# Memory keys, memory values and the inner output gate as plain fp32 products in a hybrid RWKV-7 and chunk-attention block

## The chip, the cores and the metric

The kernel runs on the 8 cores of one Trainium2 chip as one program. Each core makes 128 of the 1024 output rows, from its own window of 1024 input rows; no core waits for another. The metric is the device time of one execution in microseconds (us), which is that of the slowest core. Below, mm is a matrix product on TensorE; a kt is one of the 8 slices of 128 that a contraction over 1024 is cut into.

## The reference, cut to what matters

The block has three stages: token mixing, cross-attention into 256 memory rows, and a gated feed-forward net. The change touches the two quantities marked here:

```
proj = rms_norm(x) @ w_in                     # one product, cut into groups
y_a  = rwkv7(r, k, v, zw, za) * g             # zg: 160 columns of proj
g    = sigmoid(shifted(zg)) @ gate_up         # <- zg is "the output gate's inner projection"
y_b  = chunk_attention(q, k, v)
x    = x + rms_norm((sigmoid(ga) * (y_a @ Wa) + sigmoid(gb) * (y_b @ Wb)) @ w_out)
m    = rms_norm(mem, g_mem)                   # 256 rows of 1024
k, v = split(m @ w_kv_mem)                    # <- memory keys and values, 512 columns each
x    = x + rms_norm(attend(h @ w_q, k, v) @ w_o)
x    = x + rms_norm(swiglu(rms_norm(x)))
```

`shifted(z)` mixes each row with the row before it: z + (z of the row before - z) * mix.

## The kernel before, in words

**Two phases.** `mix_phase` does the token mixing and all that depends on the memory rows alone; `tail_phase` does the rest. They use other SBUF tensors in the same space, so the tail starts, its weight loads included, when every engine is through with `mix_phase`.

**How a product is made.** Most products of `mix_phase` are split: a weight and an activation are each cut into a high part (rounded to the fp32r type, `w_hi`, `act_hi`) and a low part (the remainder, `w_lo`, `act_lo`), and `project` (L620 to L622) adds three fp32r mms per kt: high by high, high weight by low activation, low weight by high activation. A weight block of 128 output channels (512 KB) goes through three steps: SyncE loads it into one of two raw places (`w_raw`, L530), ScalarE copies it into one of two `w_hi` places (L865), GpSimd subtracts to make `w_lo` (L548). The raw place is then free for the block two later, and SyncE waits for just that. The blocks in `WHOLE_BLOCKS` (r and aq) skip the split: TensorE multiplies the raw fp32 weight with `h_own`, the unsplit activations of the core's 128 rows and the row before (L667), and SyncE waits until that product is done before it loads the block two later into the raw place. The profile shows an fp32 mm as two MATMUL records.

**What sets the order.** The work is written out by hand as iterations 0 to 9 of 18 slots. In iteration i TensorE projects pair i of heads, makes the scan matrices of pair i-1, and runs the state recurrence of pair i-2: 14 steps `seq1` to `seq14`, each a product of TensorE (L639) and an update on VectorE (L1099). Tables (`PE_MEMORY`, `ACT_MEMORY`, `VEC_MEMORY`) say in which slot each engine does what; each engine works strictly in its own order, with semaphores between. PSUM is dealt out as five places (`PLACES`), and a product waits until the reader of the one before has emptied the place.

**Iteration 8 (`PAIRS`) around the change.** No pair is left to project, so the slots hold the two branch gates `ga` and `gb` (slots 0 to 7, L648) and the memory work. On TensorE, in order:
- slot 8: seq11, `mT0` and `mT1` (L677), the transposes of the normed memory rows into PSUM places X and T;
- slot 9: seq12, `TB` (L741, place X);
- slot 10: seq13, `TQ` (L741, place T), `mk0`, `mk1`;
- slot 11: seq14, `TK` (L741), `mk2`, `mk3`;
- slot 12: yv and Y (L758, L766), `X32`, `mv0`, `mv1`;
- slot 13: `D32`, `mv2`, `mv3`; slot 14: `F`, `ownF`; slot 15: KE, ownK, ownQ, `mV0`; slot 16: QE, H, `mV1`;
- slot 17: `l1`, `l2`, two blocks of the inner gate projection, each followed by a ScalarE copy (L1048), a VectorE shift (L1094) and a sigmoid.

After `mT0` and `mT1` ScalarE makes the high part of the scaled memory rows (L1038, 8 instructions, into columns 0 to 255 of `act_hi`) and VectorE the low part (L1153, 8 instructions); only VectorE's last gives the PSUM place free. Behind them on VectorE come a step of the triangular inverse (`levels`, L1169 and L1171) and then the state update of seq12. The splits of the first two memory blocks (`LATE_SPLITS`) are held back to slot 8: on ScalarE behind `mT1`, on GpSimd as its first work there. Each later split stands on ScalarE behind the copy of a memory product (L1055), so those of l1 and l2 stand behind the copies of mv2 and mv3 and ahead of the `D32` copy (L918), for which `F` waits.

**Iteration 9** has left only seq1 to seq14 and the 16 halves of the attention branch's projection (`wb`, L654) in turn. Its 8 weight units are loaded by SyncE behind the last block (L516), into buffers that are free by then (`b_homes`).

Of the kernel before, what the change touches and what calls it, by code (L numbers as in the profile page):

```python
# [24 lines left out]
F32 = mybir.dt.float32  # L25
# [59 lines left out]
WHOLE_BLOCKS = ("r", "aq")  # L85
# [45 lines left out]
LATE_SPLITS = [SPLIT_BLOCKS.index((name, PAIRS)) for name in ("mk0", "mk1")]  # L131
# [202 lines left out]
ACT_MEMORY = {0: ["load"], 2: ["squares"], 3: ["root_of_mean"], 4: ["ga"], 5: ["scaled"], 8: ["gb", "mT0", "mT1", "splits"], 10: ["mk0", "mk1"], 11: ["mk2", "mk3"], 12: ["mv0", "mv1"], 13: ["mv2", "mv3"], 15: ["mV0"], 16: ["mV1"], 17: ["l1", "l2"]}  # L334
# [5 lines left out]
VEC_MEMORY = {3: ["mean"], 4: ["factor"], 8: ["mT0", "mT1"], 17: ["l1", "l2"]}  # L340
# [13 lines left out]
def mix_phase(e, mix):  # L354
# [73 lines left out]
    mem_in, m_sq, m_ms, m_root, m_rs, m_xn, m_hi = e.sem("mem_in", "m_sq", "m_ms", "m_root", "m_rs", "m_xn", "m_high")  # L428
# [55 lines left out]
    b_homes = [vz[:], L[:], bt[:], kq[:], kt_[:], flat(bias[:]), flat(A_lane[:]), kz[:]]  # L484
# [10 lines left out]
    def _(sp):  # L495
# [43 lines left out]
    def _(pool):  # L539
# [10 lines left out]
        def split_after(name, i):  # L550

            n = split_of(name, i) + SPLITS
            if n not in LATE_SPLITS:
                split(n)
# [36 lines left out]
        for i in range(ITERATIONS):  # L591
            for slot in range(SLOTS):
                if i < PAIRS:
                    for name in POOL_NEXT.get(slot, ()):
                        next_pair(name, i)
                if (i, slot) == (PAIRS, 8):
                    for n in LATE_SPLITS:
                        split(n)
                for name in steps_at(i, slot):
                    product, _, last = product_of(name)  # L600
                    if last and product in SPLIT_NAMES and product != "ak":
                        split_after(product, i)
                if slot == 13 and i < PAIRS:
                    split_after("ak", i)

    @block.tensor
    def _(pe):
# [23 lines left out]
        def step(name, i):  # L631
# [30 lines left out]
            elif name in ("r", "aq"):  # L662
                pe.wait_ge(own_made, 1)
                w = loaded(pe, name, i)
                tokens = slice(0, P + 1) if name == "r" else slice(1, P + 1)
# [5 lines left out]
            elif name in ("l1", "l2"):  # L671
                project(name, i, range(KT), [slice(SEQ - RECENT, SEQ)])
# [6 lines left out]
            elif name[:2] in ("mk", "mv"):  # L679
# [3 lines left out]
                project(name, i, range(KT), [mem_cols])  # L683
# [170 lines left out]
    def _(act):  # L854
# [12 lines left out]
        def split_after(name, i):  # L867

            n = split_of(name, i) + SPLITS
            if n not in LATE_SPLITS:  # L870
                split(n)
# [137 lines left out]
        def memory(name, i):  # L1009
# [17 lines left out]
            elif name == "splits":  # L1027
                for n in LATE_SPLITS:
                    split(n)
# [4 lines left out]
            elif name in ("mT0", "mT1"):  # L1034
                filled_with(act, name, i)
                for k in range(4):
                    kt = 4 * part + k
                    done = go(e.hi[:, kt, mem_cols], two_of(name)[:, k * MEM:(k + 1) * MEM], ACT.Copy, scale=e.par[:, Q_MEM + kt:Q_MEM + kt + 1])  # L1038
                done.then_inc(m_hi, 1)
# [6 lines left out]
            elif name in ("l1", "l2"):  # L1046
                filled_with(act, name, i)
                go(e.sgate[:, part - 1], one_of(name)[:, P:2 * P], ACT.Copy, scale=om[:, Q_LORA + part:Q_LORA + part + 1]).then_inc(scaled, 1)  # L1048
# [30 lines left out]
    def _(vec):  # L1079
# [11 lines left out]
        def shift_own(dst, mix_, name, i):  # L1091
            vec.wait_ge(scaled, scaled_to(name, i))
            first = 0 if name == "r" else P - 1
            stt(out=dst, in0=one_of(name)[:, first:first + P], scalar=mix_, in1=dst, op0=ALU.mult, op1=ALU.add).then_inc(emptied[ONE], 1)  # L1094
# [46 lines left out]
        def memory(name, i):  # L1141
# [7 lines left out]
            elif name in ("mT0", "mT1"):  # L1149
                vec.wait_ge(m_hi, part + 1)  # L1150
                for k in range(4):
                    kt = 4 * part + k
                    done = stt(out=e.lo[:, kt, mem_cols], in0=two_of(name)[:, k * MEM:(k + 1) * MEM], scalar=e.par[:, Q_MEM + kt:Q_MEM + kt + 1],  # L1153
                               in1=e.hi[:, kt, mem_cols].bitcast(F32), op0=ALU.mult, op1=ALU.subtract)
                done.then_inc(emptied[PLACES[name][0]], 1)
# [659 lines left out]
```

## Time and profile before

| | |
|---|---|
| median of 3 runs | 992.59 us (988.45 to 993.21) |
| the profiled execution | 987.41 us |
| its span on the slowest core, core 7 | 985.6 us |
| spans of the 8 cores | 969.9 to 985.6 us |
| PE busy | 855.8 us (87%) |
| DVE, ACT, POOL busy | 544.6, 453.6, 231.8 us |
| mean DMA rate | 119 GB/s |

PE is TensorE, DVE VectorE, ACT ScalarE, POOL GpSimd, SP SyncE. Times in the views are from the first instruction of the core; PEclk is the clock that was granted to TensorE as a share of 2.4 GHz (0.50 is 1.2 GHz). A piece of the timeline is one or more instructions of one line: start, length to the end of the last, and in brackets the idle time before it and the work whose end closed it. `mix_phase` runs to about 755 us, the tail from there to the end.

### The profile page before, as it was taken

Reading aid. Unit: us, or ns where it says so; the run is one execution under the profiler, and the core shown is the slowest. Engines: PE = TensorE matmul, PEld = TensorE weight load, DVE = VectorE, ACT = ScalarE, POOL = GpSimd, SP = SyncE. Lnnn points to the kernel's source line nnn. Section 1 sums busy time; section 2 is a strip of 40 time slices with the busy share of each in tenths; the row PEclk is TensorE's granted clock in tenths of the full one; section 3 lists DMA queues with packets and bytes.
Section 4 is the critical chain, followed back from the end, with each engine's and each line's share of the span. In section 5 each row is a group of like instructions: output and inputs, shape, how many; then the busy total and the mean of one; then the engine's idle time right before and its main releaser. Section 6 shows DMA issues by size and latency. Waiting matters only on the chain. (4 is left out here: it accounts for less than half of the span.)

```text
span 985.6 us, 20192 instructions; the slowest of 8 cores (969.9 to 985.6 us)
## 1 busy us (share of the span) xinstructions
PE 855.8 (87%) x8590; PEld 673.9 (68%) x8590; DVE 544.6 (55%) x1074; ACT 453.6 (46%) x669; POOL 231.8 (24%) x106
## 2 busy tenths in 40 slices
PE   2799899899899899989989989997886685679976
PEld 2578688679578669759758868645762364379965
DVE  3411774574764664754665565445224474169866
ACT  5335463453452454435345345254411254268764
POOL 0215408007106204404403503402600100000000
PEclk9799999899999999989999999997999597779989
DMA  7312313102202202212212112562532992269993
GB/s 238 122 62 79 114 35 99 65 25 89 86 25 84 75 24 83 79 32 77 71 52 76 45 49 77 178 179 73 172 130 88 303 333 74 60 187 329 326 337 118
DMA packets 37801, 117.05 MB, mean 119 GB/s; under 512 B 4016, under 2 KB 5056, under 8 KB 37584
## 3 DMA queue, kind: packets, MB, share of 16 engines
q1 hardware_dynamic: 31360, 101.07, 31.8%
q10 hardware_dynamic: 6352, 14.69, 4.8%
q8 instruction: 69, 1.13, 0.5%
q14 instruction: 20, 0.16, 0.1%
HBM read 115.17 MB, written 5.82 MB: 123 GB/s over the span
## 5 line engine op out<-in xcount | busy, mean ns | idle before, releaser
L620 PE MATMUL banks<-act_hi,w_hi 128*128 128x512 f32 (+2 forms) x608 | 229.3, 377 | 8.9 <-PEq L230 6.7
L621 PE MATMUL banks<-act_lo,w_hi 128*128 128x512 f32 (+2 forms) x608 | 211.2, 347 | 0.0
L622 PE MATMUL banks<-act_hi,w_lo 128*128 128x512 f32 (+2 forms) x608 | 210.9, 347 | 0.0
L548 POOL TENSOR_TENSOR w_lo<-w_raw,w_hi 128x1024 fp32r<-128x1024 f32 x41 | 97.9, 2389 | 350.5 <-ACT w_hi L865 350.5
L620 PEld LDWEIGHTS banks<-act_hi,w_hi 128*128 128x128 f32 x608 | 116.5, 192 | 42.4 <-issue 19.8
L622 PEld LDWEIGHTS banks<-act_hi,w_lo 128*128 128x128 f32 x608 | 116.6, 192 | 12.4
L621 PEld LDWEIGHTS banks<-act_lo,w_hi 128*128 128x128 f32 x608 | 117.0, 192 | 10.3 <-issue 1.9
L1584 DVE TENSOR_TENSOR tail_w_low<-tail_w_ring,tail_w_high 128x704 fp32r<-128x704 f32 (+1 forms) x106 | 107.1, 1023 | 29.5 <-ACT tail_w_high L1483 24.6
L1483 ACT ACTIVATE tail_w_high<-tail_w_ring 128x704 fp32r<-128x704 f32 (+1 forms) x106 | 95.4, 900 | 48.5 <-PE banks L1382 30.3
L1169 DVE TENSOR_TENSOR lane_products<-a_lanes,inverse_lanes 128x126 f32<-128x126 f32 (+22 forms) x248 | 82.4, 332 | 6.2
L1099 DVE SCALAR_TENSOR_TENSOR state<-banks,chunk_decay,chunk_add 128x64 f32<-128x64 f32 x112 | 31.6, 282 | 96.6 <-PE banks L639 96.4
L1171 DVE TENSOR_TENSOR inverse_lanes<-inverse_lanes,lane_products 128x126 f32<-128x126 f32 (+22 forms) x248 | 65.7, 265 | 8.5
L1380 PE MATMUL banks<-tail_w_high,tail_act_high 128*128 128x352 f32 (+1 forms) x168 | 62.0, 369 | 6.0 <-DVE tail_act_low L1597 4.9
L639 PEld LDWEIGHTS banks<-state,chunk_map 64*64 64x64 f32 x416 | 20.5, 133 | 67.1 <-DVE state L1099 36.7
L1209 DVE TENSOR_TENSOR kt_tok<-kt_tok,banks 128x1024 f32<-128x1024 f32 x8 | 9.8, 1221 | 92.9 <-PE banks L639 92.9
L1381 PE MATMUL banks<-tail_w_high,tail_act_low 128*128 128x352 f32 (+1 forms) x168 | 59.4, 354 | 0.0
L1382 PE MATMUL banks<-tail_w_low,tail_act_high 128*128 128x352 f32 (+1 forms) x168 | 59.3, 353 | 0.0
L639 PE MATMUL banks<-state,chunk_map 64*64 64x64 f32 x416 | 34.9, 245 | 23.0 <-DVE state L1099 23.0
L865 ACT ACTIVATE w_hi<-w_raw 128x1024 fp32r<-128x1024 f32 x41 | 43.4, 1062 | 6.7 <-DMA w_raw<-in_wblocks 6.4
L569 POOL TENSOR_TENSOR bt<-gates,mem_v 128x1024 f32<-128x1024 f32 x8 | 19.3, 2409 | 105.9 <-DVE gates L1139 105.9
L1380 PEld LDWEIGHTS banks<-tail_w_high,tail_act_high 128*128 128x128 f32 x168 | 33.6, 200 | 11.4 <-DVE tail_act_low L1597 6.1
L1381 PEld LDWEIGHTS banks<-tail_w_high,tail_act_low 128*128 128x128 f32 x168 | 34.0, 202 | 1.8
(282 smaller groups left out, 1503.4 us busy)
## 6 DMA issues: line engine op xcount, KB each, us to landing
w_raw<-in_wblocks SPq DMA_DIRECT2D x59, 512.0 KB, 3.7
tail_w_ring<-in_units SPq DMA_DIRECT2D x46, 512.0 KB, 10.2
tail_w_ring<-in_ffn_units SPq DMA_DIRECT2D x64, 352.0 KB, 7.2
bias_scratch<-ext_scratch SPq DMA_DIRECT2D x8, 640.0 KB
bias<-bias_scratch ACTq DMA_DIRECT2D x8, 640.0 KB, 4.2
x_tok<-in_x_win SPq DMA_DIRECT2D x8, 512.0 KB, 11.5
w_raw<-in_mix_units SPq DMA_DIRECT2D x8, 512.0 KB, 4.4
tail_gain_rows<-in_g_rows ACTq DMA_DIRECT2D x7, 512.0 KB, 12.1
```

Source lines behind the costliest of these rows:

```text
L548: tt(wlo[:, n % SPLITS], loaded(pool, *SPLIT_BLOCKS[n]), whi[:, n % SPLITS].bitcast(F32), ALU.subtract).then_inc(w_lo, 1)
L620: mm(to, whi[:, s, kt], e.hi[:, kt, cols], start=kt == 0, stop=False)
L621: mm(to, whi[:, s, kt], e.lo[:, kt, cols], start=False, stop=False)
L622: last = mm(to, wlo[:, s, kt], e.hi[:, kt, cols], start=False, stop=kt == KT - 1)
L639: one = lambda n: mm(*n, start=True, stop=True, skip_group_check=True)
L1169: tt(W, each(A_lane[:, s, s + 1:], pairs), row, ALU.mult).then_inc(inv, 1)
L1171: tt(T_lane[:, s + 1:, 0:pairs], T_lane[:, s + 1:, 0:pairs], W, ALU.subtract).then_inc(inv, 1)
L1380: mm(to, hi, w_high, start=kt == first, stop=False)
L1381: mm(to, lo, w_high, start=False, stop=False)
L1382: last = mm(to, hi, w_low, start=False, stop=kt == last_kt)
L1483: go(whi[:, k % SPLIT_RING, 0:width_of(u)], ring[:, u % RING, 0:width_of(u)], ACT.Copy).then_inc(w_hi, 1)
L1584: tt(wlo[:, k % SPLIT_RING, part], ring[:, u % RING, part], whi[:, k % SPLIT_RING, part].bitcast(F32), ALU.subtract).then_inc(w_lo, 1)
```

## The change

Ten products are made as r and aq are: the four blocks of memory keys, the four of memory values, and l1 and l2. Their weights stay raw, and their activations unsplit: the scaled memory rows are kept in fp32 in two free buffers (`vz` and `bias`, named `mem_T`), and l1 and l2 read `h_own`, which holds 129 rows where before they took 256 columns. VectorE's low parts go, and ScalarE's copy gives the PSUM place free. The buffers of the `wb` units are put in another order, with one wait more on SyncE.

```diff
-WHOLE_BLOCKS = ("r", "aq")
+WHOLE_BLOCKS = ("r", "aq") + tuple(f"{name}{h}" for name in ("mk", "mv") for h in range(4)) + ("l1", "l2")
-LATE_SPLITS = [SPLIT_BLOCKS.index((name, PAIRS)) for name in ("mk0", "mk1")]
-ACT_MEMORY = {..., 8: ["gb", "mT0", "mT1", "splits"], ...
+ACT_MEMORY = {..., 8: ["gb", "mT0", "mT1"], ...
-VEC_MEMORY = {3: ["mean"], 4: ["factor"], 8: ["mT0", "mT1"], 17: ["l1", "l2"]}
+VEC_MEMORY = {3: ["mean"], 4: ["factor"], 17: ["l1", "l2"]}
...
-    b_homes = [vz[:], L[:], bt[:], kq[:], kt_[:], flat(bias[:]), flat(A_lane[:]), kz[:]]
+    mem_T = [ap.rearrange("p (k t) -> p k t", t=MEM) for ap in (vz[:], flat(bias[:]))]
+    b_homes = [L[:], bt[:], kq[:], kt_[:], flat(A_lane[:]), vz[:], flat(bias[:]), kz[:]]
...
-            elif n == B_UNITS - 2:
+            elif n == B_UNITS - 4:
                 sp.wait_ge(inv, INVERSE_OPS * PAIRS)
+            elif n == B_UNITS - 3:
+                product_done(sp, f"mv{MH - 1}", PAIRS)
...                                                   # GpSimd, slot 8
-                if (i, slot) == (PAIRS, 8):
-                    for n in LATE_SPLITS:
-                        split(n)
...                                                   # TensorE
-            elif name in ("r", "aq"):
+            elif name in ("r", "aq", "l1", "l2"):
                 pe.wait_ge(own_made, 1)
                 w = loaded(pe, name, i)
-                tokens = slice(0, P + 1) if name == "r" else slice(1, P + 1)
+                tokens = slice(1, P + 1) if name == "aq" else slice(0, P + 1)
...
-            elif name in ("l1", "l2"):
-                project(name, i, range(KT), [slice(SEQ - RECENT, SEQ)])
...
                 taken_out(pe, "mT0", i)
                 taken_out(pe, "mT1", i)
-                project(name, i, range(KT), [mem_cols])
+                w = loaded(pe, name, i)
+                for kt in range(KT):
+                    last = mm(banks[0][:, mem_cols], w[:, kt], mem_T[kt // 4][:, kt % 4], start=kt == 0, stop=kt == KT - 1)
+                last.then_inc(done, 1)
...                                                   # ScalarE
-                    done = go(e.hi[:, kt, mem_cols], two_of(name)[:, k * MEM:(k + 1) * MEM], ACT.Copy, scale=...)
-                done.then_inc(m_hi, 1)
+                    done = go(mem_T[part][:, k], two_of(name)[:, k * MEM:(k + 1) * MEM], ACT.Copy, scale=...)
+                done.then_inc(emptied[PLACES[name][0]], 1)
...
-                if name[:2] != "mV":
-                    split_after(name, i)
...                                                   # VectorE
-            elif name in ("mT0", "mT1"):
-                vec.wait_ge(m_hi, part + 1)
-                for k in range(4):
-                    kt = 4 * part + k
-                    done = stt(out=e.lo[:, kt, mem_cols], in0=two_of(name)[:, k * MEM:(k + 1) * MEM], scalar=...,
-                               in1=e.hi[:, kt, mem_cols].bitcast(F32), op0=ALU.mult, op1=ALU.subtract)
-                done.then_inc(emptied[PLACES[name][0]], 1)
```

## Rows read from the trace of the kernel before

**Rows 1.** Span and mean granted clock of the slowest core.

```profile
core 7: 985.6 us, clock 0.935
```

**Rows 2.** Busy time by stretch: window, length, engines busy, PEclk, DMA share, GB/s.

```profile
671.00:681.00 10.00, 3.67 (x27) 2.97 (x25) 9.26 (x20) 4.70 (x9) 4.67 (x2) 0.65 0.27 82
681.00:688.40 7.40, 7.40 (x52) 7.27 (x52) 1.72 (x10) 2.36 (x3) 1.42 (x1) 0.78 0.08 33
714.90:722.20 7.30, 6.21 (x145) 6.04 (x145) 0.28 (x1) 1.19 (x2) 1.15 (x1) 0.77 0.93 345
733.70:754.80 21.10, 21.03 (x106) 7.98 (x104) 4.32 (x15) 0.68 (x2) 0.00 (x0) 1.00 0.00 1
```

**Rows 3.** Timeline of TensorE, 671 to 735 us: start, length, work, idle before.

```profile
671.05 0.33 PE L639 MATMUL banks<-state,chunk_map 64*64 64x64 f32 x4
673.18 1.25 PE L741 MATMUL banks<-consts,bt 128*128 128x128 f32 x8 [1.80 <-DVE act_lo L1153]
678.97 0.48 PE L639 MATMUL banks<-state,chunk_map 64*64 64x64 f32 x4 [4.53 <-DVE state L1099]
680.99 0.56 PE L620 MATMUL banks<-act_hi,w_hi 128*128 128x256 f32 x1
...
688.34 0.33 PE L639 MATMUL banks<-state,chunk_map 64*64 64x64 f32 x4
689.51 0.35 PE L620 MATMUL banks<-act_hi,w_hi 128*128 128x256 f32 x1
...
695.44 0.45 PE L758 MATMUL banks<-v_own,own_v_rows 64*64 64x64 f32 x8
...
714.94 3.54 PE L639 MATMUL banks<-probs,inverse 64*64 64x64 f32 x59 [4.47 <-issue]
...
730.73 0.38 PE L620 MATMUL banks<-act_hi,w_hi 128*128 128x256 f32 x1 [0.85 <-DVE sig_gate L1094]
...
733.71 1.88 PE L654 MATMUL banks<-v_cm,att_out 128*128 128x512 f32 x4
```

**Rows 4.** Timeline of VectorE, 671 to 679 us.

```profile
671.47 3.23 DVE L1153 SCALAR_TENSOR_TENSOR act_lo<-banks,par,act_hi 128x256 fp32r<-128x256 f32 x8 [2.60 <-ACT act_hi L1038]
674.61 1.78 DVE L1169 TENSOR_TENSOR lane_products<-a_lanes,inverse_lanes 128x108 f32<-128x108 f32 x1
676.43 2.29 DVE L1171 TENSOR_TENSOR inverse_lanes<-inverse_lanes,lane_products 128x108 f32<-128x108 f32 x1
```

**Rows 5.** Timeline of GpSimd, 672 to 690 us.

```profile
673.92 4.67 POOL L548 TENSOR_TENSOR w_lo<-w_raw,w_hi 128x1024 fp32r<-128x1024 f32 x2 [47.36 <-ACT w_hi L865]
```

**Rows 6.** Timeline of ScalarE, 669 to 715 us.

```profile
669.86 3.04 ACT L1038 ACTIVATE act_hi<-banks,par 128x256 fp32r<-128x256 f32 x8
...
711.13 0.37 ACT L1055 ACTIVATE k_cm<-banks 128x256 f32<-128x256 f32 x1
712.56 1.06 ACT L865 ACTIVATE w_hi<-w_raw 128x1024 fp32r<-128x1024 f32 x1 [1.07 <-DMA w_raw<-in_wblocks]
713.65 1.19 ACT L918 ACTIVATE inverse<-banks 32x512 f32<-32x512 f32 x2
```

**Rows 7.** TensorE elsewhere: `r`, a `ga` half pair, `F` in iteration 7, a tail product.

```profile
605.02 1.95 PE L667 MATMUL banks<-h_own,w_raw 128*128 128x129 f32 x16
613.89 2.02 PE L639 MATMUL banks<-probs,inverse 64*64 64x64 f32 x59
627.46 3.70 PE L648 MATMUL banks<-w_raw,h_own 128*128 128x512 f32 x8
834.38 3.67 PE L1427 MATMUL banks<-mem_k,tail_cross_q_T 128*128 128x256 f32 x8 [0.69 <-ACT tail_cross_q_T L1537]
```

**Rows 8.** Loads of SyncE: blocks landing from 660 us, a `wb` unit, the tail's first.

```profile
DMA to landing us min/median/max: 3.5/3.7/5.7
...
a_lanes<-in_mix_units SPq DMA_DIRECT2D x1, 512.0 KB, 11.9
...
755.44 4.77 SPq L1354 DMA_DIRECT2D tail_w_ring<-in_units  x8
```

More of the change, by code:

```diff
@@ L333 @@
 ACT_FIRST = {**ACT_NEXT, 4: ["l0"], 5: [], 6: ["up0", "sq"], 7: ["up1", "v"], 8: [], 9: ["exps", "root"]}
-ACT_MEMORY = {0: ["load"], 2: ["squares"], 3: ["root_of_mean"], 4: ["ga"], 5: ["scaled"], 8: ["gb", "mT0", "mT1", "splits"], 10: ["mk0", "mk1"], 11: ["mk2", "mk3"], 12: ["mv0", "mv1"], 13: ["mv2", "mv3"], 15: ["mV0"], 16: ["mV1"], 17: ["l1", "l2"]}
+ACT_MEMORY = {0: ["load"], 2: ["squares"], 3: ["root_of_mean"], 4: ["ga"], 5: ["scaled"], 8: ["gb", "mT0", "mT1"], 10: ["mk0", "mk1"], 11: ["mk2", "mk3"], 12: ["mv0", "mv1"], 13: ["mv2", "mv3"], 15: ["mV0"], 16: ["mV1"], 17: ["l1", "l2"]}
 VEC_SCAN = {0: ["rk"], 1: ["A"], 2: ["B"], 7: ["own"], 11: ["blocks"], 12: ["X32"], 15: ["KE", "ownK", "ownQ"], 16: ["QE", "H"]}
@@ L550, in split_after @@
         def split_after(name, i):
-            n = split_of(name, i) + SPLITS
-            if n not in LATE_SPLITS:
-                split(n)
+            split(split_of(name, i) + SPLITS)
         def next_pair(name, i):
@@ L595, in _ @@
                         next_pair(name, i)
-                if (i, slot) == (PAIRS, 8):
-                    for n in LATE_SPLITS:
-                        split(n)
                 for name in steps_at(i, slot):
@@ L867, in split_after @@
         def split_after(name, i):
-            n = split_of(name, i) + SPLITS
-            if n not in LATE_SPLITS:
-                split(n)
+            split(split_of(name, i) + SPLITS)
         def load_lora_up(i):
@@ L1026, in memory @@
                 go(mem_st[:, 2:4], mem_st[:, 0:2], ACT.Sqrt).then_inc(m_root, 1)
-            elif name == "splits":
-                for n in LATE_SPLITS:
-                    split(n)
             elif name == "scaled":
@@ L1037, in memory @@
                     kt = 4 * part + k
-                    done = go(e.hi[:, kt, mem_cols], two_of(name)[:, k * MEM:(k + 1) * MEM], ACT.Copy, scale=e.par[:, Q_MEM + kt:Q_MEM + kt + 1])
-                done.then_inc(m_hi, 1)
+                    done = go(mem_T[part][:, k], two_of(name)[:, k * MEM:(k + 1) * MEM], ACT.Copy, scale=e.par[:, Q_MEM + kt:Q_MEM + kt + 1])
+                done.then_inc(emptied[PLACES[name][0]], 1)
             elif name in ("ga", "gb"):
@@ L1047, in memory @@
                 filled_with(act, name, i)
-                go(e.sgate[:, part - 1], one_of(name)[:, P:2 * P], ACT.Copy, scale=om[:, Q_LORA + part:Q_LORA + part + 1]).then_inc(scaled, 1)
+                go(e.sgate[:, part - 1], one_of(name)[:, 1:P + 1], ACT.Copy, scale=om[:, Q_LORA + part:Q_LORA + part + 1]).then_inc(scaled, 1)
                 taken_out(act, name, i)
@@ L1092, in shift_own @@
             vec.wait_ge(scaled, scaled_to(name, i))
-            first = 0 if name == "r" else P - 1
-            stt(out=dst, in0=one_of(name)[:, first:first + P], scalar=mix_, in1=dst, op0=ALU.mult, op1=ALU.add).then_inc(emptied[ONE], 1)
+            stt(out=dst, in0=one_of(name)[:, 0:P], scalar=mix_, in1=dst, op0=ALU.mult, op1=ALU.add).then_inc(emptied[ONE], 1)
         def state(name, i):
```

3 lines of the change are left out of this document (1 added, 2 removed).

## The prediction
> **What bounds the kernel now**
>
> First the spans: the slowest core takes 985.6 us [rows 1], the profiled execution 987.41 us, so 1.8 us lie around the span. Then the timeline of TensorE where the changed products stand, 671 to 735 us, and beside it those of VectorE, ScalarE and GpSimd. The chain of waits that ended last goes back through the tail to its start, which follows the end of `mix_phase`; the tail's first weight load is issued at 755.44 us [rows 8], and nothing of the tail is loaded sooner. So what ends `mix_phase` earlier moves the tail as a whole. From the first `wb` half on, TensorE is busy 21.03 of 21.10 us at full clock [rows 2]; the change does not touch that stretch. The question is how much earlier the first `wb` half (733.71 us, the start of iteration 9) can start, counted from seq12 at 671.05 us, up to which nothing changes [rows 3].
>
> Between the two the reader should see three things. TensorE stands still for 1.80, 4.53 and 4.47 us [rows 3]. Its clock is at half (1.2 GHz) behind each of the long pauses: the clock column has 0.65, 0.78 and 0.77, and `F` takes 3.54 us where the same work takes 2.02 us an iteration before [rows 2, 3, 7]. And all three pauses come from the splitting, not from the mms: VectorE works 3.23 us on low parts ahead of the inverse step and of the update of seq12 [rows 4]; the two instructions of that step take 1.78 and 2.29 us for 108 elements while GpSimd makes `w_lo` for 4.67 us [rows 4, 5]; and the last pause is ScalarE, which holds the `D32` copy behind a split that waits for a weight block [rows 6].
>
> **The change part by part, sum from 671.05 us**
>
> *Up to mk0.* TB needs place X, which ScalarE now gives free: half of the 8 copies that start at 669.86 us and take 3.04 us are done at 671.4 us, all at 672.9 us [rows 6]; fp32 output instead of fp32r I take at no other price. The low parts (3.23 us) and the late splits are gone, so the inverse step and the update of seq12 no longer hold up seq13. TB and seq13 are through by 672.7 us (seq14 with TK, the same kind of work, takes 688.34 to 689.51 us, 1.17 us [rows 3]); TQ starts when the copies end, at 673.0 us, and mk0 0.9 us later, at 673.9 us. mk0 starts at 680.99 us now [rows 3]: **-7.1 us**. Bounds: no wait for the copies at all gives 671.05 + 2 x 1.17 = 673.4 us (-7.6); TQ at half clock (seq13 and TQ take 678.97 to 680.99 us now, 2.02 for 1.17 at full clock) gives -6.2.
>
> *The eight memory products.* A pair of split products takes 689.51 to 695.44 us, 5.93 us at full clock, and there are four; the first pair took 680.99 to 688.34, 7.35 us, since the clock was still at half for part of it [rows 2, 3]. An fp32 mm of 256 columns is two records. The nearest rows: 8 records of that very shape take 3.67 us in the tail at half clock, so 0.229 each at full; 8 records of 512 columns take 3.70 us, half of that per record is 0.231; 16 records of 129 columns take 1.95 us, 0.122 each, or 0.242 scaled to 256 columns [rows 7]. With 16 records a product and the drain of the last counted once, I take 0.228 and 3.65 us a product (bounds 3.55 and 3.87). Four pairs cost 29.2 us where they cost 7.35 + 3 x 5.93 = 25.1: **+4.1 us** (bounds +3.3 and +5.8). So the mms themselves get dearer, by 5.5 us at equal clock; 1.4 us of it comes back because the clock has no reason to fall ahead of mk0.
>
> FP8 and Floating Point Precision (the Trainium skill, section TensorE Precision Notes) counts a true fp32 product as four passes; against three reduced ones that gives, as an estimate, 4/3 of 2.97 = 3.95 us a product and a sum 2.4 us smaller. The rows of the shape itself lie below that, and I go by them.
>
> *Their weight blocks.* A raw place is now free only when its product is done. The block for mk2 is issued at the end of mk0 and needed after mk1, seq14 and TK: 3.65 + 1.17 = 4.8 us later; mk3 has TK and mk2, the same 4.8; the later ones have at least as much, as yv, Y and X32 or D32 stand between the pairs. Landing takes 3.5 to 5.7 us, 3.7 in the median [rows 8], and the eight loads of `wb` units that share the queues come behind. I take **0**; at worst 5.7 for all, 0.9 + 0.1 us ahead of three pairs: +3.0. The moved buffers cost nothing: the `wb` units are issued behind l2's block from about 707 us as now, the slowest lands in 11.9 us [rows 8], and wb0 is wanted at 724 us, the later units 1.3 us apart and more. ScalarE's and GpSimd's splits (8 each) stood beside TensorE except for the pause below. If that cover failed, a late `wb` unit would hold TensorE for what it is late.
>
> *The pause ahead of F.* ScalarE's order is copy of mv3, split of l2, two `D32` copies. The split waits for its block until 712.56 us and takes 1.06 us [rows 6]. Without it the pause is the mv3 copy 0.37, `D32` 1.19 and a hand-over of 0.1: 1.7 us instead of 4.47: **-2.8 us**. What is late next is ScalarE's own copying, and no transfer.
>
> *F.* Full clock: 2.02 instead of 3.54 us: **-1.5 us** (0 if 1.7 us of pause are enough to bring the clock down).
>
> *l1 and l2.* l2 holds TensorE 730.73 to 733.71, 2.98 us; the r product with 129 columns takes 1.95 us with its drain, 1.88 to the next start [rows 3, 7]. Twice: **-2.2 us**. The 0.85 us between them (ScalarE, VectorE) stays.
>
> Sum: -7.1 + 4.1 + 0 - 2.8 - 1.5 - 2.2 = **-9.5 us**. On the profiled execution's own time that is 987.4 - 9.5 = 977.9 us. The median of the runs is 992.59 us, 5.2 above that one execution, so I lay the same difference on the median: **983.1 us**. The check at 733.71: wb0 should start near 724.2 us.
>
> **The rivals**
>
> *The clock stays down (chance 0.12).* For: after a pause of only 1.80 us TB already took 1.25 us and the stretch had 0.65 [rows 2, 3], and there will still be two waits of some tenths and one of 1.7 us. Against: between 671 and 674 us TensorE would have pauses of 0.5 us together, where now it has 1.80 and then 4.53. If the half clock lasted over 10 us as now (about 674 to 684 us), the denser products lose 5 us and F its 1.5: -9.5 + 6.5 = -3.0, 989.6 us.
>
> *Weight blocks come late: slower (chance 0.05).* Place: TensorE ahead of mk2, mv0 and mv2, and nowhere else. With a landing time T each of the three waits is T - 4.7 us; the gain is gone when T = 4.7 + 9.5 / 3 = 7.9 us. The split ring had a block loaded as soon as the copy of its forerunner was made, and this cover is what the change gives up. For: units that share the queues take up to 11.9 us, at which the sum is -9.5 + 3 x 7.2 = +12, 1004.7 us. Against: no block of this stretch took over 5.7 [rows 8], and here each is alone on the queues.
> TensorE: Matmul & The Clock Gate (the Trainium skill, HAM oscillation) says that a product which waits for a load in each step also finds its clock throttled each time. By that rule this rival decides sooner, as the half-clock price comes on top of each wait: an `F`-like 1.5 us each, from T = 6.4 us on.
>
> *Nothing to be seen (chance 0.08).* The end of `mix_phase` moves but the time does not: the tail is bound by its loads and a core that comes earlier meets the others' traffic. For: core times differ by their tails too. Against: all cores run the same code and move alike, and the tail's loads are issued by its own start [rows 8]. Time: 990 to 993 us.
>
> The forecast has the remaining 0.75, with a range of its own of -7 to -11.5 us (from the bounds above, not all at once): 981 to 985.6 us. The runs before scatter over 4.8 us, which widens both ends.
>
> **How the numbers follow**
>
> I call a difference of over 0.5% (5 us) a change, which is about what a measurement of this kernel can tell from none. Faster: the forecast, 0.75, and 0.07 for rivals that take only part: 0.82. Within: most of the clock case and of the no-change case, 0.13. Slower: 0.05. The range of 8 in 10 is the forecast's with the scatter, and up to the clock case: 977 to 989.5 us.
>
> **What would show it**
>
> - VectorE: no `act_lo`; the inverse step behind seq11's update at some 0.3 us an instruction, seq13 with no wait on VectorE; mk0 near 673.9 us.
> - Each memory product 16 records, 3.6 to 3.7 us; PEclk 1.00 from 671 to 700 us.
> - Blocks in `w_raw` landing in 3.5 to 4 us, no TensorE wait for them.
> - F after a pause of 1.7 us and 2.0 us long; l1 and l2 at 1.9 us; wb0 near 724 us; the tail's first load near 746 us, and everything behind as far apart as before.
> - Wrong if records of 256 columns take over 0.25 us, if a pause with a DMA as its releaser stands ahead of mk2, mv0 or mv2, or if the stretch of iteration 9 has got longer.

## The result and the profile after

The changed kernel takes 988.12 us (median of 20 runs) where the kernel before takes 992.39 (20 runs beside them). The ratio is 0.9949, with a 95% interval of 0.9928 to 0.9969: 5.1 us less, 3.1 to 7.1. The forecast was 9.5 us less. (Undisturbed runs alone are compared; in the profiled execution of after two of the eight cores ran at a lower clock in their tails, so whole spans don't compare and the length of the changed stage does.)

The timeline of TensorE on core 7 of the changed kernel (start in us, duration, work, idle time before it and its releaser). seq12 (669.05) stands 2.00 us sooner than in the execution of before, so 2.00 is to be added for a comparison with [rows 3]:

```profile
669.05 0.33 PE L636 MATMUL banks<-state,chunk_map 64*64 64x64 f32 x4
669.48 1.09 PE L739 MATMUL banks<-consts,bt 128*128 128x128 f32 x8
670.50 0.33 PE L636 MATMUL banks<-state,chunk_map 64*64 64x64 f32 x4
670.94 1.09 PE L739 MATMUL banks<-consts,kq 128*128 128x128 f32 x8
...
671.87 1.89 PE L680 MATMUL banks<-v_cm,w_raw 128*128 128x256 f32 x8
...
673.60 1.89 PE L680 MATMUL banks<-bias,w_raw 128*128 128x256 f32 x8
675.32 1.89 PE L680 MATMUL banks<-v_cm,w_raw 128*128 128x256 f32 x8
...
706.13 1.99 PE L636 MATMUL banks<-probs,inverse 64*64 64x64 f32 x59 [1.74 <-issue]
...
713.91 0.27 PE L636 MATMUL banks<-v_tok,kt_tok 64*64 64x64 f32 x1
713.92 0.28 PE L636 MATMUL banks<-f_rows,kq_tok 64*64 64x64 f32 x3
714.02 0.29 PE L636 MATMUL banks<-v_tok,kt_tok 64*64 64x64 f32 x5
717.26 1.77 PE L636 MATMUL banks<-v_tok,kt_tok 64*64 64x64 f32 x54 [2.94 <-issue]
...
720.76 3.81 PE L664 MATMUL banks<-h_own,w_raw 128*128 128x129 f32 x16 [0.69 <-ACT mem_v L1048]
725.41 3.81 PE L664 MATMUL banks<-h_own,w_raw 128*128 128x129 f32 x16 [0.84 <-DVE sig_gate L1084]
729.01 2.19 PE L651 MATMUL banks<-decay,att_out 128*128 128x512 f32 x4
```

Down to `F` nearly all is as forecast: no wait at TB, seq13, TQ or mk0, memory products without a gap, a shorter pause ahead of `F`, and `F` at full clock. Then comes something that before does not have. `H` is 30 mms, 60 MATMUL records; six records in, TensorE stands for 2.94 us with no semaphore to name, and from there `H`, `l1` and `l2` run at half clock. (Below, a record is one MATMUL record: an fp32 mm has two, an fp32r mm or a transpose one.) The windows of the same core say it in the clock (window, length, engines busy, PEclk, DMA share, GB/s):

```profile
673.00:704.40 31.40, 31.32 (x280) 26.60 (x278) 5.52 (x10) 4.08 (x10) 0.00 (x0) 1.00 0.38 118
706.00:715.00 9.00, 6.56 (x214) 6.01 (x214) 2.38 (x4) 1.82 (x4) 0.00 (x0) 1.00 0.98 271
717.00:729.00 12.00, 10.21 (x90) 9.40 (x91) 1.57 (x2) 1.27 (x3) 0.00 (x0) 0.50 0.40 131
```

1.00 up to 715 us, then, behind the pause, 0.50, where [rows 2] had 0.65 and 0.78 in the first half of the stage. The DMA share is 0.98 in the stretch in which the pause begins. Every core has it, always with 54 records of `H` left: 3.49, 1.02, 1.30, 1.58, 2.96, 1.38, 2.94 and 2.94 us on cores 0 to 7. On core 1 it is the shortest, and the clock holds:

```profile
712.37 1.04 PE L636 MATMUL banks<-v_tok,kt_tok 64*64 64x64 f32 x54 [1.02 <-issue]
...
714.69 2.05 PE L664 MATMUL banks<-h_own,w_raw 128*128 128x129 f32 x16 [0.69 <-ACT mem_v L1048]
717.59 2.05 PE L664 MATMUL banks<-h_own,w_raw 128*128 128x129 f32 x16 [0.84 <-DVE sig_gate L1084]
```

What is in flight then: SyncE's queue on core 7 has issued seven unit loads of 512 KB back to back (start, duration of the issue):

```profile
704.80 0.43 SPq L518 DMA_DIRECT2D decay<-in_mix_units  x1
...
708.43 0.65 SPq L518 DMA_DIRECT2D bias<-in_mix_units  x1
```

and in the half microsecond 714.5 to 715, inside the pause, the DMA view of core 7 has, beside unit data, one packet of a queue of another kind (packets, MB, share of 16 engines):

```profile
q1 hardware_dynamic: 29, 0.12, 61.6%
q8 instruction: 1, 0.02, 12.4%
```

Over the whole span that queue moves few packets, after and before:

```profile
q8 instruction: 68, 1.11, 0.5%
```
```profile
q8 instruction: 69, 1.13, 0.5%
```

1.13 MB / 69 = 16.4 KB a packet. The whole program of before has some 17,200 TensorE records, 249 to a packet. So theory A: TensorE reaches the end of the instructions that it holds, and the next packet of them stands behind the burst of unit loads. Its rival, theory B: the pause belongs to `H` itself or to the dense run of short instructions, whatever the loads do.

All runs are read by one table: per core, the time from the first memory transpose (mT0) to the first `mV`, from there to the first `wb`, and to the end of iteration 9; means over the eight cores in us, with the range of the middle column. From the first `wb` to the end of iteration 9 it is 21.3 us in the mean, 21.5 in after and in the run with 80 more transposes.

```
kernel                        mT to mV   mV to wb (cores)    mT to end of it. 9   time ratio to before
before                        52.0       11.6                84.8                 1
after                         45.2       14.7 (10.6-17.6)    81.4                 0.9949
units 2 to 7 held behind H    45.3        9.5                76.1                 0.9884
units spread                  45.7        9.3                76.3                 0.9880
spread, units loaded twice    45.6       13.5                80.5                 0.9956
l1 and l2 alone               49.5       11.4 (9.3-14.0)     82.2                 0.9961
l1 and l2 alone, spread       50.5        9.3                81.1                 0.9960
before, spread                53.8       11.4                86.5                 0.9995
before, late splits wait      50.2       11.4                82.9                 1.0022
before, no low memory parts   49.1       11.3                81.7                 (1 execution)
16 transposes more            47.2       11.8 (10.7-15.0)    80.4                 (1 execution)
80 transposes more            55.3       15.3 (13.9-17.6)    92.1                 (1 execution)
```

### The profile page after: what moved, and what is told of

Read it like the earlier page. It is cut to its first block and busy times, and to the rows that moved or that the text cites. A ratio compares the mean times of both kernels' runs of the same rounds, so it can differ in the third digit from the quotient of the medians.

```text
span 988.5 us, 19984 instructions; the slowest of 8 cores (964.3 to 988.5 us)
## 1 busy us (share of the span) xinstructions
PE 873.3 (88%) x8510; PEld 687.7 (70%) x8510; DVE 538.8 (55%) x1066; ACT 443.0 (45%) x659; POOL 208.1 (21%) x96
## 3 DMA queue, kind: packets, MB, share of 16 engines
q8 instruction: 68, 1.11, 0.5%
## 5 line engine op out<-in xcount | busy, mean ns | idle before, releaser
L617 PE MATMUL banks<-act_hi,w_hi 128*128 128x512 f32 (+1 forms) x528 | 205.6, 389 | 7.3 <-PEq L229 6.8
L618 PE MATMUL banks<-act_lo,w_hi 128*128 128x512 f32 (+1 forms) x528 | 188.0, 356 | 0.0
L619 PE MATMUL banks<-act_hi,w_lo 128*128 128x512 f32 (+1 forms) x528 | 187.5, 355 | 0.0
L550 POOL TENSOR_TENSOR w_lo<-w_raw,w_hi 128x1024 fp32r<-128x1024 f32 x31 | 74.2, 2394 | 281.8 <-ACT w_hi L863 281.7
L617 PEld LDWEIGHTS banks<-act_hi,w_hi 128*128 128x128 f32 x528 | 100.5, 190 | 40.3 <-issue 19.8
L619 PEld LDWEIGHTS banks<-act_hi,w_lo 128*128 128x128 f32 x528 | 100.7, 191 | 12.4
L618 PEld LDWEIGHTS banks<-act_lo,w_hi 128*128 128x128 f32 x528 | 101.1, 192 | 10.3 <-issue 1.9
L1364 PE MATMUL banks<-tail_w_high,tail_act_low 128*128 128x352 f32 (+1 forms) x168 | 64.6, 384 | 0.0
L1365 PE MATMUL banks<-tail_w_low,tail_act_high 128*128 128x352 f32 (+1 forms) x168 | 64.4, 383 | 0.0
L664 PE MATMUL banks<-h_own,w_raw 128*128 128x129 f32 (+1 forms) x288 | 39.6, 295 | 2.4 <-DVE sig_gate L1084 1.7
```

The costliest lines, as they stand in the source:

```text
L550: tt(wlo[:, n % SPLITS], loaded(pool, *SPLIT_BLOCKS[n]), whi[:, n % SPLITS].bitcast(F32), ALU.subtract).then_inc(w_lo, 1)
L617: mm(to, whi[:, s, kt], e.hi[:, kt, cols], start=kt == 0, stop=False)
L618: mm(to, whi[:, s, kt], e.lo[:, kt, cols], start=False, stop=False)
L619: last = mm(to, wlo[:, s, kt], e.hi[:, kt, cols], start=False, stop=kt == KT - 1)
L1364: mm(to, lo, w_high, start=False, stop=False)
L1365: last = mm(to, hi, w_low, start=False, stop=kt == last_kt)
```

## The experiments

**1. Hold the burst** (the changed kernel with five of seven units loaded behind `H`).

```diff
             if n == 0:
                 product_done(sp, "TK", PAIRS)
+            elif n == 2:
+                product_done(sp, "H", PAIRS)
```

> The changed kernel with one more wait on SyncE: the wb units 2 to 7 are issued only when product H is done; units 0 and 1 as before. In the changed kernel TensorE stands still for 1.0 to 3.5 us in the middle of H (54 of its 60 records left), on all eight cores, with no semaphore there. Theory A (TensorE's own instructions are fetched from memory and the fetch lies behind the seven unit loads that are issued 705 to 709 us): the pause goes, H takes 1.1 us, l1 and l2 take 2.05 us instead of up to 3.81, and from mT0 to the end of iteration 9 every core takes 76 to 77 us (changed kernel 77.1 to 84.3); time 983 to 985 us where before has 992. Theory B (the fetch can't keep up with a dense stream of short instructions, whatever the loads do): pause and half clock stay, time as changed, 987 to 989 us.

Measured: 980.05 us, ratio 0.9884 [0.9864, 0.9903]: 11.5 us less than before, faster than both kernels and than the 983 to 985 us expected. The timeline of core 7, the lines with idle time ahead of `wb`:

```profile
711.71 1.08 PE L638 MATMUL banks<-f_rows,kq_tok 64*64 64x64 f32 x57 [0.58 <-DVE own_v_rows L1197]
715.07 2.05 PE L666 MATMUL banks<-h_own,w_raw 128*128 128x129 f32 x16 [0.69 <-ACT mem_v L1050]
717.97 2.05 PE L666 MATMUL banks<-h_own,w_raw 128*128 128x129 f32 x16 [0.84 <-DVE sig_gate L1086]
```

No pause in `H`, l1 and l2 at 2.05 us. Two cores keep a rest of 0.49 and 0.20 us, with 54 records left again. The loads are the cause, not the products.

**2. Spread the same loads** over the stage, one unit behind each of five weight blocks, with no unit loaded later than in the changed kernel. (Units 0 to 3 wait for `mT1`, `TB`, `TQ` and `TK`, which use their buffers.)

```diff
+SPREAD = ("mk2", "mk3", "mv0", "mv1", "mv2")
...
+            if BLOCK_ORDER[b][0] in SPREAD:
+                load_b_unit(SPREAD.index(BLOCK_ORDER[b][0]))
...
-        for n in range(B_UNITS):
+        for n in range(len(SPREAD), B_UNITS):
```

> The changed kernel with wb units 0 to 4 loaded one at a time behind the blocks mk2, mk3, mv0, mv1 and mv2, so that only three units are left behind l2's block. Theory A: as with the held units, no pause in H or one well under 1 us, 76 to 77 us from mT0 to the end of iteration 9, 983 to 985 us. A price may show where a block now shares the queues with a unit: landing 5 us instead of 3.7, slack 4.6, at most 0.4 us ahead of mk3, mv0, mv2. Theory B: pause stays, 987 to 989 us.

979.97 us, 0.9880 [0.9863, 0.9897]; no pause in `H` on any core. The price shows on core 7, a wait for a weight block of the kind the forecast looked for:

```profile
705.34 1.97 PE L683 MATMUL banks<-v_cm,w_raw 128*128 128x256 f32 x8 [0.35 <-DMA w_raw<-in_wblocks]
```

There are five such waits, of 0.21 to 0.66 us, on four cores, against a mean of 5.4 us between mV and `wb` that the burst costs (14.7 and 9.3).

**3. The burst alone, put back.** The spread kernel loads the five units a second time behind l2's block, with the same bytes and the same values.

```diff
+        for n in range(len(SPREAD)):
+            sp.dma_start(halves(b_homes[n]), halves(d["mix_units"][GATE_UNITS + n])).then_inc(b_in[n], 16)
...
-                pe.wait_ge(b_in[n], 16)
+                pe.wait_ge(b_in[n], 32 if n < len(SPREAD) else 16)
```

> The spread kernel with units 0 to 4 loaded a second time, to the same places, behind l2's block as the changed kernel does; the same instructions on all other engines, but wb waits for the second load. Theory A: the pause in H is back, 1 to 3.5 us, the clock falls behind it on most cores, and the time is that of the changed kernel, 987 to 989 us. Theory B: no difference to the spread kernel.

987.87 us, 0.9956 [0.9939, 0.9972]: the loss is back. The timeline of core 2:

```profile
720.58 1.77 PE L641 MATMUL banks<-v_tok,kt_tok 64*64 64x64 f32 x54 [3.39 <-issue]
724.08 3.81 PE L669 MATMUL banks<-h_own,w_raw 128*128 128x129 f32 x16 [0.69 <-ACT mem_v L1053]
```

A second execution of the same kernel asked whether the place is a matter of luck:

> A second look at the kernel that loads units 0 to 4 twice, to see whether the place of the pause repeats. If the pause is TensorE waiting for its own instructions, it is bound to a place in the program: on all eight cores in H with 54 records left, as in the first look. If it is bound to the traffic alone, the place moves from core to core and look to look.

Pauses of 2.29, 1.38, 1.19, 3.03, 3.85, 1.57, 1.19 and 3.11 us on cores 0 to 7, 1.11 to 3.39 in the first execution, and 54 records left in all sixteen. The length varies and the place does not.

**4. Move the place in the stream.** TensorE makes the eight `TB` transposes of iteration 8 three times (16 records more; the edit below) and eleven times (80 more), with the loads untouched.

```diff
-                for t in range(NT):
+                for t in list(range(NT)) * (3 if (name, i) == ("TB", PAIRS) else 1):
```

> The changed kernel with the eight TB transposes of the last iteration made three times: 16 mms more in TensorE's instruction stream, about 1.7 us more work ahead of mk0, nothing else altered. Loads, burst and operands of H are as in the changed kernel. Theory A (TensorE waits for its own next instructions behind the burst of unit loads): the pause keeps its place in the count of instructions, so it moves 16 mms towards the front: it stands in QE with some 10 of its mms left, ahead of H, on all cores where it is seen, again 1 to 4 us, and H runs through. Theory B (the pause belongs to H, to what its mms read or to the moment at which the unit loads land): it stays in H with 54 mms left.

On all eight cores the pause has left `H` and stands in `QE` (1.19 to 2.85 us). Core 7, with `QE` ahead of `H`:

```profile
710.68 1.02 PE L636 MATMUL banks<-f_rows,kq_tok 64*64 64x64 f32 x50 [0.57 <-DVE own_v_rows L1195]
712.91 0.34 PE L636 MATMUL banks<-f_rows,kq_tok 64*64 64x64 f32 x8 [1.20 <-issue]
```

Behind the pause come these 8 records of `QE` and two more among the first of `H`, so from six records into `H` it moved by 6 + 10 = 16, the number added. Counted in the order of their starts over all products, the pause stands 538 records behind the first of `mT0` on every core of the changed kernel, in both executions with the burst put back, and here.

> As the run with 16 more, but the TB transposes of the last iteration are made eleven times: 80 mms more, about 8.7 us more work ahead of mk0. Theory A: the place in the stream falls 80 mms sooner, at the end of the product behind F (B), some 6.5 us behind the first unit load's issue where it was 9.5; the pause stands there or, if the instructions were asked for before the burst filled the queues, it is gone; nothing in H in either case. Theory B: it stays in H with 54 mms left.

Theory A's "nothing in H" fell, and in a way that speaks for the mechanism. The first place is near where A put it, behind `KE` and `ownK` and ahead of `ownQ`, 540 records behind the first of `mT0`: 0.83 and 0.76 us on cores 0 and 7, and 1.11 to 1.73 us on the others, there put down to a semaphore of VectorE. But there is a second: `H` stops on all cores with 6 records left, for 3.15 to 4.79 us. Core 0, between the two pauses:

```profile
718.78 0.34 PE L636 MATMUL banks<-own_f_rows,kq_tok 64*64 64x64 f32 x8 [0.83 <-issue]
719.06 0.66 PE L687 MATMUL banks<-consts,k_cm 128*128 128x128 f32 x4
719.64 1.08 PE L636 MATMUL banks<-f_rows,kq_tok 64*64 64x64 f32 x57
720.51 0.27 PE L636 MATMUL banks<-v_tok,kt_tok 64*64 64x64 f32 x1
720.52 0.22 PE L636 MATMUL banks<-f_rows,kq_tok 64*64 64x64 f32 x1
720.53 0.27 PE L636 MATMUL banks<-v_tok,kt_tok 64*64 64x64 f32 x1
720.57 0.23 PE L636 MATMUL banks<-f_rows,kq_tok 64*64 64x64 f32 x2
720.62 0.99 PE L636 MATMUL banks<-v_tok,kt_tok 64*64 64x64 f32 x52
726.41 0.49 PE L636 MATMUL banks<-v_tok,kt_tok 64*64 64x64 f32 x6 [4.79 <-issue]
```

8 + 4 + 57 + 1 + 1 + 1 + 2 + 52 = 126 MATMUL records, each with a weight load: 252 from one place to the next, against 249 to a packet from the totals. That is one packet of instructions. TensorE went through it in 721.6 - 718.8 = 2.8 us, while the next packet had to come through full DMA engines. The expectation had counted one place and forgotten that the next follows a packet later.

Runtime: NRT & Kernel Launch (the Trainium skill, Instruction fetch mechanics) describes just such a stream: blocks of 256 instructions, fetched by DMA while the block before runs, and a crossing that is "mostly hidden". The size agrees with these runs (252 records); hidden it is not, at up to 4.79 us.

The packets can be followed one by one, as the DMA records give the time at which each moves. On core 7 of the changed kernel the packet seen above moves from 714.85 to 715.85 us, and TensorE goes on at 717.26. So it is everywhere: in all 53 pauses without a semaphore, of 0.2 us or more, that stand between `F` and the first `wb` half in the runs of this document, TensorE goes on 1.2 to 1.6 us after an instruction packet has landed. And the packet is late because it starts late. Measured from the moment at which TensorE passes the place one packet sooner (record 411), it starts to move 3.0 to 5.4 us later on the eight cores of the changed kernel, and 0.3 to 1.7 us later with the loads spread; the move itself takes 0.9 to 1.2 us in both. The half microsecond from 715 us on core 7 of the spread kernel has this packet and nothing else:

```profile
q8 instruction: 1, 0.02, 15.1%
```

**5. Half of the change: l1 and l2 alone.**

```diff
-WHOLE_BLOCKS = ("r", "aq")
+WHOLE_BLOCKS = ("r", "aq", "l1", "l2")
```

> The kernel before with only l1 and l2 made as plain fp32 products; memory keys and values stay split, with late splits and low parts. From the rows before: the pause ahead of F falls from 4.47 to 1.7 us (-2.8), F at full clock (-1.5), l1 and l2 1.1 us shorter each (-2.2): sum -6.5, if no pause in H comes in. Theory A: the unit loads start at 707.6 us as before and H comes 4 us earlier than before, so a pause of 0 to 2 us may stand in H; then -3 to -6.5. Theory B: a pause as in the changed kernel on every core, and -3. So 986 to 989 us.

988.41 us, 0.9961 [0.9945, 0.9976]. A pause is here too, but further on, in l1. The timeline of core 5:

```profile
724.07 0.82 PE L667 MATMUL banks<-h_own,w_raw 128*128 128x129 f32 x5 [0.69 <-ACT mem_v L1053]
726.79 1.49 PE L667 MATMUL banks<-h_own,w_raw 128*128 128x129 f32 x11 [1.90 <-issue]
```

The eight memory products have 24 records each when split and 16 when plain, so the whole change has 64 fewer records and 64 fewer weight loads ahead of `F`: half a packet, which is what shifts the places from `QE` and l1 to the one in `H`. (Cores 0, 1, 4 and 5 have the pause in l1, 0.25 to 1.90 us; cores 0, 6 and 7 one early in `QE`, 0.45 to 1.55 us, again 538 records behind the first of `mT0`, and 127 ahead of l1's; cores 2 and 3 have neither.)

The same with the loads spread, and spreading by itself, without any of the change (in both, the units lie in the buffers in another order, so that the first are free early):

> The kernel before with only l1 and l2 as plain fp32 products, and wb units 0 to 4 loaded one at a time behind mk2 to mv2. The gate half alone took 82.2 us in the mean of the cores from mT0 to the end of iteration 9, where before takes 84.8, with pauses inside l1 and ahead. Theory A (instruction fetch behind the unit loads): the pauses go and the whole -6.5 us of pause ahead of F, F's clock, l1 and l2 shows: 78 to 79 us, time 985 to 986 us. Theory B': the gate half is worth only what the trace showed with the loads in one burst: 82 us, 988 us.

> The kernel before with nothing changed but the same spreading of wb units 0 to 4. There is no pause inside a product before, so theory A expects no gain from spreading by itself: the pause ahead of F is ScalarE's split of l2, which waits for its block; with fewer loads beside it the block lands in 4 us instead of 5.2, so F may start 0.5 to 1.5 us sooner, time 990.5 to 992 us. The rival (spreading is worth its 8 us to any of these kernels, and the plain products nothing): 984 us.

l1 and l2 alone with spread loads: no pause, stage 81.1 us, 987.58 us, 0.9960 [0.9931, 0.9990]. The expected stage of 78 to 79 us was missed: while the splitting stays, a unit ahead of a block makes the block late (mT to mV 50.5 instead of 49.5; on core 2 ScalarE waits up to 2.13 us for a block, where it waited 0.36). Before with spread loads: stage 86.5 us, 1.7 more, time 0.9995 [0.9971, 1.0018]. So spreading gives nothing to the kernel before, where the burst does no harm. Against that 86.5, the gate half brings 5.4 us (81.1) and the memory half 4.8 more (76.3).

**6. What held up seq13 and mk0.** In the kernel before, GpSimd's two late splits are held until VectorE is through with its inverse step.

```diff
                 if (i, slot) == (PAIRS, 8):
+                    pool.wait_ge(inv, INVERSE_OPS * (PAIRS - 1) + 1 + 2 * sum(LEVELS_AT.get(n, 0) for n in range(9)))
```

> The kernel before with one more wait on GpSimd: it begins the two late splits of slot 8 only after VectorE's inverse step of that slot. If the two slow inverse instructions (1.78 and 2.29 us) are slow because GpSimd works beside them, they take 0.3 us each, the update of seq12 and seq13 come 3.5 us sooner, and mk0 starts when its w_lo is made, 3.3 us sooner, at full clock for longer; 4 to 5 us less from mT0 to the end of iteration 9, 988 us. If they are slow for another reason (the clock of TensorE can't be it; the low parts just before them can), nothing gets faster and mk0 comes later.

VectorE on core 7:

```profile
671.12 0.26 DVE L1170 TENSOR_TENSOR lane_products<-a_lanes,inverse_lanes 128x108 f32<-128x108 f32 x1
671.41 0.27 DVE L1172 TENSOR_TENSOR inverse_lanes<-inverse_lanes,lane_products 128x108 f32<-128x108 f32 x1
...
671.80 2.43 DVE L1170 TENSOR_TENSOR lane_products<-a_lanes,inverse_lanes 128x96 f32<-128x96 f32 x1
674.26 2.31 DVE L1172 TENSOR_TENSOR inverse_lanes<-inverse_lanes,lane_products 128x96 f32<-128x96 f32 x1
```

The pair that took 1.78 and 2.29 us [rows 4] takes 0.26 and 0.27, and the next pair, now the one beside GpSimd, takes 2.43 and 2.31: one GpSimd instruction of 4.69 / 2 = 2.35 us each. The slowness goes with GpSimd and not with the instruction. mk0 follows seq12 after 674.26 - 667.56 = 6.7 us instead of 9.9, as expected. The time did not follow, though: 1.0022 [0.9998, 1.0046] where a gain was expected, with the stage 1.9 us shorter; why is open (below). SBUF — State Buffer (the Trainium skill, SBUF: two separate sides) has VectorE, for an instruction with two SBUF inputs, and GpSimd share a pair of ports that one instruction holds to its end; these four durations agree.

The low parts of the memory rows alone left out of the kernel before (its products then lack `act_lo` of these rows):

> The kernel before without VectorE's eight low parts of the memory rows (the products read what stood in those columns, so this part of the computation is left out); place X and T are given free by ScalarE. It splits the first term of the sum, -7.1 us up to mk0, in the low parts themselves and the two inverse instructions slowed beside GpSimd. Expected: the inverse step is over before GpSimd begins its splits, so both slow instructions take 0.3 us; seq13 follows TB without a wait, and mk0 starts when its w_lo is made, 5.3 us after the start of ScalarE's w_hi copies, 676.5 us on core 7's scale, 4.5 us sooner than before, with the clock at full. Rival: GpSimd slows the inverse steps of the next slot instead, and mk0 is no sooner than 680 us.

mk0 starts at 675.62 us with seq12 at 670.27, 5.4 us behind it where before has 9.9 and after 2.8. So 4.6 of the 7.1 us ahead of mk0 come from VectorE's low parts, together with the inverse pair that they push beside GpSimd (it takes 0.26 and 0.27 us here), and the rest is the split of the weight: mk0 waits 2.37 us for `w_lo` there. Another pair falls beside GpSimd instead and takes 2.37 and 2.32 us, but seq13 no longer waits for it.

**7. ScalarE's copies in another order**, on top of the spread kernel: the two `D32` copies ahead of mv2's and mv3's.

> The spread kernel with ScalarE's two D32 copies of iteration 8 ahead of the copies of mv2 and mv3 instead of behind them. The pause ahead of F, 1.74 us in the changed kernel, goes; F follows mv3 directly. mT0 to the end of iteration 9 takes 74.6 us (spread kernel 75.8 at its best), time 1.7 us below the spread kernel's 980, 978 us. Rival: F then waits for TB's or T's other readers or TensorE meets its instruction fetch sooner, and the 1.7 us come back as a pause elsewhere.

The pause ahead of `F` is gone and the stage is 74.0 to 75.2 us on six cores (84.7 and 85.8 on cores 3 and 2, at a mean granted clock of 0.92). As the rival in the expectation had it, the pause in `H` comes back, 538 records behind `mT0`, on two cores: 0.26 us on core 0 and 0.76 on core 2. The time, 979.89 us, 0.9889 [0.9845, 0.9933], can't be told from that of the spread kernel, 979.97.

## Why the prediction was right and where it failed

By its own steps, on core 7, from seq12 on (all against [rows 3]):

- *Up to mk0, -7.1.* mk0 starts 671.87 - 669.05 = 2.82 us behind seq12; 2.85 was forecast, 9.94 was before. Right, and by the way forecast: TQ starts 0.06 us after ScalarE's last copy of the memory rows has ended (670.88 and 670.94).
- *The memory products, +4.1.* A product takes 1.73 x 2 = 3.46 us from start to start, where 3.65 was taken. So a record of 256 columns costs 0.216 us here, and the tail's rows [rows 7], a half clock row halved, gave 0.228. From mk0 to the pause ahead of `F`: 704.39 - 671.87 = 32.5 us, before 710.47 - 680.99 = 29.5, so +3.0: over-sized by 1.1 us. The estimate by the four passes of FP8 and Floating Point Precision (the Trainium skill, TensorE Precision Notes) had come to 3.95 us a product; the measured 3.46 decides. (A fourth of an fp32 mm takes 0.108 us here and a mm of the split product 0.12, and it was this 0.12 that the estimate multiplied.)
- *Weight blocks, 0.* Right for the blocks in this execution: no TensorE wait for one on any core. It was near the edge: with the same loads up to there, the held kernel waits 0.47 us on one core and the one with 16 more transposes 0.20 to 0.76 us on five.
- *Pause ahead of F, -2.8, and F, -1.5.* 4.47 to 1.74 us and 3.54 to 1.99. Right, and the clock stayed at 1.00 behind that pause. But both terms were read from one core. In before the pause is 3.8 to 4.9 us on cores 0, 2, 4 and 7 and 2.8 to 3.0 on the others, and on three of these `F` ran at full clock already; so the change had less to win there.
- *l1 and l2, -2.2.* On core 1, 719.48 - 714.69 = 4.79 us from l1 to `wb` for 6.95 before: -2.2. On core 7 8.25 us: +1.3.
- *Sum.* At `F`'s end core 7 is 8.4 us ahead (forecast 7.3). At l1 it is 4.0 ahead, at `wb` 2.7 (733.71 and 729.01 + 2.00), where 9.5 was forecast.

**The step that failed** is the sentence "The moved buffers cost nothing". It asked of the burst of unit loads one thing only, whether the units come in time for `wb`, and they did. It did not ask who else needs the DMA engines in those 12 us. TensorE does, for its own instructions. Before, the same burst went out from 707.63 us on, and `QE` began at 723.39, as the DMA engines emptied. Windows of core 7 of the kernel before (DMA share and GB/s at the end):

```profile
720.00:722.00 2.00, 2.00 (x75) 2.00 (x73) 0.08 (x1) 0.00 (x0) 0.00 (x0) 1.00 0.89 358
722.00:724.00 2.00, 1.43 (x56) 1.12 (x53) 1.54 (x3) 0.60 (x1) 0.00 (x0) 1.00 0.10 37
```

The packet for `QE` came late there too: it starts to move 2.6 to 5.2 us after TensorE passed the place one packet sooner. But TensorE then took 6.2 to 7.7 us over what it held, on core 7 716.17 to 723.41, with the half clock of `F` in it, and the packet came in time; on cores 2 and 3 only just, with pauses of 0.07 and 0.15 us. The change took this slack away in two ways. With `F` at full clock it is 6.2 to 6.7 us from place to place (cores 3, 5 and 6 of before). And half a packet fewer instructions put the places where only dense work lies between them: 4.3 us, 710.04 to 714.31 on core 7 of the changed kernel. The run with l1 and l2 alone has the places of before and pauses on six cores, by 0.2 to 1.9 us, so the move of the places is not needed for a pause; how much it adds no run separates. So "what is late next is ScalarE's own copying, and no transfer" is wrong as well: it was a transfer, of TensorE's own instructions.

The price has two parts. On the mean over the cores mV to `wb` is 14.7 us with the burst and 9.3 with the loads spread, 5.4 apart: 2.2 are the pause itself (mean of the eight), and 3.2 the half clock behind it. The rival *the clock stays down* had the mechanism at a wrong place and cause, at 674 to 684 us behind small waits; there the clock was 1.00. The rival *weight blocks come late* named the right resource, the loads' way in, and a wrong customer.

The measured 988.12 us lies outside the forecast's own 981 to 985.6 us and inside the 977 to 989.5 us only because this was widened to take in the clock case. That a lost half of the gain still fell in is luck: no rival had the cause.

With the burst held the same products shorten the stage of core 7 from 86.3 to 75.8 us, 10.5 us, and the time by 11.5 (9.6 to 13.5). The forecast's 9.5 with the products at their measured +3.0 is 10.6. So the sum was sound for this core without the collision, but for the term of the products. In the mean over the cores the stage gets 8.7 us shorter; the cores with the long pause ahead of `F`, 7 among them, gain most, and in the profiled execution of before they are the four slowest.

**Open.** The tail, from the end of iteration 9 to the last output, is 224.8 us before (mean over the cores) and 226.6 after, 226.9 and 227.7 in the spread and the held kernel, and 224.9 to 228.4 in the others. One profiled execution each can't tell 2 us there from scatter. The run with the late splits held up had a shorter stage and no shorter time; its trace is of the fastest of its executions, 985.48 us where their median is 994.28, so the stage may be no fair sample, and this stays open too. The trace shows when an instruction packet moves and not when it was asked for; that it was asked for as TensorE passed the place before is assumed.

## What to carry to other kernels

When a pause goes, look at what it kept apart, and not only at who waits for what: a burst of loads that nobody waits for can still stop an engine that runs through small instructions fast, since its instructions come through the same DMA engines. Such a pause has no semaphore, stands at the same instruction on every core, ends shortly after a packet of the instruction queue has landed, and moves by as many instructions as are put ahead of it; spreading or holding the loads takes it away for a few lines of code (here 5.1 us of gain became 11.5). Judge a rewrite in parts by the stage each core shows, as half of this change (l1 and l2) and all of it gave the same time while a common loss hid the rest.

## What the runs showed of the hardware

- TensorE's instructions come in packets of 16.4 KB; 126 or 127 MATMUL records with their weight loads lie between two ends of packets. In 64x64 fp32 mms that is 2.8 us of work; 127 records of 256 columns would take 27.4 us, an estimate at 0.216 us each. Where the work was that short, TensorE stood for up to 4.8 us beside a burst of seven 512 KB loads, and for at most 0.8 us with them held or spread.
- TensorE goes on 1.2 to 1.6 us after the packet has landed (53 pauses). In the changed kernel the packet moves for 0.9 to 1.2 us, as with the loads spread, but it starts 3.0 to 5.4 us after TensorE passed the place before, and 0.3 to 1.7 us with the loads spread.
- The clock behind such a pause: after 2.94 us l1 and l2 both ran at half of 2.4 GHz (3.81 us each for 2.05), after 1.30 us (core 2) l1 did, after 1.38 us (core 5) neither, and 1.74 us ahead of `F` never cost anything on any core of any run. The length of the pause alone does not decide.
- A VectorE instruction over two SBUF operands takes the time of the GpSimd instruction beside it, 2.3 to 2.4 us for 0.26.
- An fp32 record of 256 columns takes 0.216 us from start to start at full clock.
